# Routing in four groups and expert units of 128 pairs, in a decoder layer on 8 cores

## The chip, the cores and the metric

One Trainium2 chip, all 8 cores. Each core computes one of the eight sequences (2048 tokens, width 1024) by itself; there is no traffic between cores. The metric is the device time of the slowest core in microseconds (us). Three runs of the kernel before gave 1156.65, 1165.1 and 1220.44 us, median 1165.1.

## The reference

```python
u = _layer_norm(x) * (1.0 + scale1) + shift1
proj = u @ w_in[l]                       # 1024 -> 2560: q, k, v, g, p
...                                      # retention on q, k, v, g; causal pooling on p
mix = jnp.concatenate([ret_out, pool_out], axis=-1) @ w_out[l]
x = _layer_norm(ALPHA * x + gate1 * mix, ln1_w[l], ln1_b[l])
u2 = _layer_norm(x) * (1.0 + scale2) + shift2
y = _hier_moe(u2.reshape(B * S, D), ...)
x = _layer_norm(ALPHA * x + gate2 * y, ln2_w[l], ln2_b[l])

def _hier_moe(u, w_group, b_group, w_router, b_router, w1, w3, w2):
    gp = jax.nn.softmax((u @ w_group + b_group).astype(jnp.float32), axis=-1)      # (T, 4)
    g_prob, g_idx = lax.top_k(gp, 1)
    el = (u @ w_router + b_router).astype(jnp.float32).reshape(T, N_GROUPS, EXPERTS_PER_GROUP)
    sel = jnp.take_along_axis(el, g_idx[:, :, None], axis=1)[:, 0]                 # (T, 8)
    top_v, top_i = lax.top_k(sel, TOP_K_INNER)                                     # 2 of 8
    cw = g_prob * jax.nn.softmax(top_v, axis=-1)
    ...
    for grp in range(N_GROUPS):          # 4 groups of 8 experts, each 1024 -> 256 -> 1024
        h = jax.nn.silu(jnp.einsum('td,edf->tef', u, w1[grp])) * jnp.einsum('td,edf->tef', u, w3[grp])
        h = h * gates[:, grp, :, None]
        y = y + jnp.einsum('tef,efd->td', h, w2[grp])
```

A token takes two experts of one group, so a core has 4096 pairs of token and expert, and 32 experts share them unevenly. One expert's w1, w3 and w2 are 128 rows of 6144 float32, 3.15 MB in HBM, and are cast to bf16 (1.57 MB in SBUF) by the DMA that loads them.

## The kernel before

The kernel is written by hand with its own semaphores. Each engine has one program (`pe_prog`, `act_prog`, `dve_prog`, `pool_prog`, `sp_prog`), and the order of the lines in it is the order of its work. Direct and indirect DMAs with a cast or an index are issued by GpSimd (POOL) into one software queue, q0; plain loads and stores by SyncE (SP) into a hardware queue, q1.

**Mixing stage.** Conditioning, projections, retention and pooling run over 16 tiles of 128 tokens. SP loads x (`x_load`, L1510) and has little else to do there.

**Output stage.** For m = 0 to 16, TensorE does `out_proj(m+1)`, transposes the modulated tile u2 and multiplies it by the router (`u2_T`, L554; `logits`, L563). VectorE has per tile the residual sum (L1036), two layer norms (L1045, L1050, L1060, L1065) and `lg_add` (L1069); two inverse roots per tile are taken by POOL (`root`, L1332), and VectorE waits for both. POOL writes each u2 tile as bf16 rows to HBM (`u2d`, L1447), and `u2_in` waits until the buffer of two tiles ago has been written. Weights of the first experts are requested in between: three at m = 6, one each at m = 9 and 14, one after the last tile.

**Routing.** After the last tile, VectorE finds group, two experts and their shares for all tokens at once (L1126 to L1149), TensorE counts ranks (L598 to L603), VectorE turns ranks into places (L1152 to L1207), and one-hot matmuls (L609, operands by L1214, L1215 and POOL L1470) invert them into lists: for each of 94 tiles of 128 places the token (`gidx`), the result row (`sidx`) and the gate (`gslot`).

**Expert stage.** There are 47 units of 256 pairs (`CAP`): one for each of 32 experts and 15 for what is over 256. A unit s runs as: two indirect gathers of 128 token rows (L1480), 16 transposes (L624), 32 matmuls of 128x256 with the weights stationary (L638), SiLU (L841) and product (L1279), 8 matmuls of 128x512 (L651), two scalings by gate (L1264) and two indirect scatters into `ytok`, float32 rows of 4 KB (L1495). A scaling waits until the scatter that last used its buffer has landed. Seven weight slots are filled in the order of the units; the load for unit s + 7 (L1428, or L1430 for the 15) is issued when unit s has been computed. All of these DMAs are in POOL's queue. Indices out of range move no row.

```python
            for s in range(NU + 1):
                gather(s + NUG)
                if s:
                    for tt in range(2):
                        ...
                        pool.wait_ge(v_y, n + 1)
                        pool.indirect_dma_start(out=ytok, ...)
                    load_w(s - 1 + NSLOT)
```

**Last stage.** When all scatters have landed, POOL adds a token's first result into `acc` by 16 accumulating DMAs (L1501), SP loads the second (L1545), and VectorE does the sum and the last layer norm (L1288, L1297, L1302); SP stores.

## Time and profile before

| | us |
|---|---|
| median of the three runs | 1165.1 |
| the profiled execution | 1157.2 |
| its span, core 1, the slowest | 1155.6 |
| span of core 4 in the same execution | 1125.8 |
| span of core 6, the fastest | 1095.9 |

The profiled execution lies 1.6 us over the span of its slowest core and 7.9 us under the median. In the page of a core the engines' busy shares stand in 40 slices of the span; the row DMA is the mean busy share of its 16 DMA engines, and GB/s what they wrote, so a load that casts float32 to bf16 counts half of what it reads. "PEclk" is the granted TensorE clock. TensorE is busy for 65% of the span of core 1, VectorE for 50%, and the chain of work that ended last spends 36% of the span in DMA. All cores run the same instructions; how many rows of an indirect DMA are moved depends on each core's routing.

### The profile page before, as it was taken

What the parts mean: (1) busy time and instruction counts of PE and PEld (TensorE: products, weight loads), DVE (VectorE), ACT (ScalarE), POOL (GpSimd) and SP (SyncE); (2) the same over time, 40 slices, a digit from 0 to 9 for tenths busy, and PEclk for the clock granted to TensorE, in tenths of its full rate; (3) what the DMA queues carried; (4) which work ended last, traced back from release to release, by engine and by line L of the source; (5) the groups of instructions that cost most, each with busy time, mean ns of one, the idle gap of its engine ahead of it and who ended that gap; (6) DMA issues with size and microseconds to landing.
All of it is one profiled execution on the core that took longest, in us unless ns stands there. A gap on an engine that the chain in (4) does not pass through costs nothing.

```text
span 1155.6 us, 16502 instructions; the slowest of 8 cores (1095.9 to 1155.6 us)
## 1 busy us (share of the span) xinstructions
PE 746.3 (65%) x5308; PEld 506.3 (44%) x5308; DVE 582.9 (50%) x1111; ACT 299.9 (26%) x470; POOL 455.4 (39%) x468
## 2 busy tenths in 40 slices
PE   0255988899988794873449766667887688890000
PEld 0223645455544562552337445445655465570000
DVE  4144454656976864784624323223444344461777
ACT  2224644563434232330012111111121112110211
POOL 3212555433221441232544533434455465536232
PEclk9998998899998777875779887878888889895555
DMA  9996164130030368553046999999899998618994
GB/s 170 183 194 142 33 142 98 48 73 1 11 106 31 80 134 155 125 103 64 0 89 108 188 197 186 189 188 179 176 203 215 202 191 162 124 34 198 254 293 164
DMA packets 47058, 157.00 MB, mean 136 GB/s; under 512 B 19322, under 2 KB 20090, under 8 KB 39808
## 3 DMA queue, kind: packets, MB, share of 16 engines
q0 software_dynamic: 36032, 120.80, 54.9%
q1 hardware_dynamic: 10944, 35.14, 9.5%
q8 instruction: 46, 0.75, 0.3%
q14 instruction: 36, 0.29, 0.1%
HBM read 250.88 MB, written 61.87 MB: 271 GB/s over the span
## 4 chain that ended last, share of the span: by engine, by line
DMA 36%; PE 30%; DVE 13%; issue 10%; POOL 5%; ACT 3%; another core or an unknown queue 1%; DVEq 1%; POOLq 0%; SPq 0%; ACTq 0%
DMA ytok<-M 18%; DMA M<-u2d,M 6%; PE pp L369 6%; PE pp L638 5%; DMA M<-w_ada 5%; DMA M<-ytok 4%; PE pp L379 4%; PE pp L545 3%; DMA u2d<-M 3%; PE pp L563 2%; DVE M L1264 2%; PE pp L651 2%; PE pp L624 1%; DVE M L1288 1%; PE pp L395 1%
## 5 line engine op out<-in xcount | busy, mean ns | idle before, releaser
L638 PE MATMUL pp<-M 128*128 128x256 bf16 x1504 | 205.9, 301 | 9.6 <-issue 8.1
L638 PEld LDWEIGHTS pp<-M 128*128 128x128 bf16 x1504 | 160.6, 108 | 45.4 <-issue 14.0
L1495 POOL DMA_INDIRECT ytok<-M x94 | 95.1, 1011 | 207.0 <-DVE M L1264 181.6
L1264 DVE SCALAR_TENSOR_TENSOR M<-pp,M,G 128x1024 f32<-128x1024 f32 x94 | 116.7, 1279 | 117.7 <-DMA ytok<-M 110.5
L1332 POOL TENSOR_TENSOR RC<-RC 128x1 f32<-128x1 f32 x64 | 73.2, 1144 | 215.6 <-DVE RC L891 214.6
L624 PE MATMUL pp<-RC,M 128*128 128x128 bf16 x752 | 66.4, 254 | 98.1 <-DMA M<-u2d,M 87.4
L830 ACT ACTIVATE M<-pp 128x1024 bf16<-128x1024 bf16 x47 | 48.1, 1024 | 284.8 <-PE pp L624 228.8
L1480 POOL DMA_INDIRECT M<-u2d,M x94 | 96.6, 1027 | 32.5 <-issue 24.6
L624 PEld LDWEIGHTS pp<-RC,M 128*128 128x128 bf16 x752 | 57.3, 115 | 118.0 <-issue 114.4
L1279 DVE TENSOR_TENSOR M<-pp,M 128x512 bf16<-128x512 f32 x47 | 32.5, 691 | 143.4 <-PE pp L638 73.7
L369 PE MATMUL pp<-M 128*128 128x512 bf16 x384 | 100.8, 413 | 3.2 <-ACT M L688 3.2
L651 PE MATMUL pp<-M 128*128 128x512 bf16 x376 | 92.8, 386 | 6.3 <-issue 5.4
L1337 POOL TENSOR_TENSOR M<-M 128x512 bf16<-128x512 f32 x32 | 40.9, 1278 | 124.0 <-DVE M L928 123.0
L545 PE MATMUL pp<-M 128*128 128x512 bf16 x256 | 71.4, 442 | 1.9 <-DVE M L993 1.9
L379 PE MATMUL pp<-M 128*128 128x512 bf16 x256 | 62.2, 387 | 2.5 <-DMA M<-w_in 2.5
L369 PEld LDWEIGHTS pp<-M 128*128 128x128 bf16 x384 | 38.5, 104 | 47.1 <-issue 15.3
L841 ACT ACTIVATE M<-pp 128x512 f32<-128x512 f32 x47 | 28.0, 597 | 118.3 <-PE pp L638 90.7
L651 PEld LDWEIGHTS pp<-M 128*128 128x128 bf16 x376 | 36.8, 99 | 44.9 <-issue 12.8
L563 PE MATMUL pp<-RC,M 128*128 128x36 f32 x256 | 42.5, 337 | 17.6 <-ACT M L803 17.6
L923 DVE TENSOR_TENSOR M<-pp,M 128x512 f32<-128x512 f32 x32 | 21.8, 688 | 60.4 <-ACT M L695 59.3
L563 PEld LDWEIGHTS pp<-RC,M 128*128 128x128 f32 x256 | 41.6, 256 | 20.2 <-issue 20.2
L545 PEld LDWEIGHTS pp<-M 128*128 128x128 bf16 x256 | 28.7, 116 | 38.7 <-issue 19.9
(200 smaller groups left out, 1182.4 us busy)
## 6 DMA issues: line engine op xcount, KB each, us to landing
M<-w POOLq DMA_DIRECT2D x32, 1536.0 KB
M<-x SPq DMA_DIRECT2D x26, 512.0 KB, 4.2
M<-w_ada POOLq DMA_DIRECT2D x12, 1024.0 KB, 22.8
...
```

Source lines behind the costliest of these rows:

```text
L369: q = pe.matmul(pb(bk), lhsT=u[:, kc, ts], rhs=wsl[blk][:, kc, :], start=(kc == 0), stop=(kc == 7))
L379: q = pe.matmul(pb(bk), lhsT=wsl[which][:, kc, hsl[h]], rhs=u[:, kc, :], start=(kc == 0), stop=(kc == 7))
L545: q = pe.matmul(pb(2 * mp + hh), lhsT=cat[t][:, kc, :], rhs=wout[:, kc, hh * 512:(hh + 1) * 512], start=(kc == 0), stop=(kc == 7))
L563: q = pe.matmul(pb(bk)[:, 0:36], lhsT=u2f[t % 2][:, kc, :], rhs=wr_sb[:, kc, :], start=(kc == 0), stop=(kc == 7))
L624: q = pe.transpose(out=pbb(a)[:, (k % 4) * 256 + tt * 128:(k % 4) * 256 + (tt + 1) * 128], in_=ug[sl[tt]][:, k * 128:(k + 1) * 128], ident ...
L638: q = pe.matmul(pb(2 + a)[:, fc * 256:(fc + 1) * 256], lhsT=ws[sl][:, k, fc * 128:(fc + 1) * 128], rhs=uTg[s % 2][:, k, :], start=(k == 0) ...
L651: q = pe.matmul(pb(4 + 2 * tt + hh), lhsT=hT[s % 2][:, fc, tt * 128:(tt + 1) * 128], rhs=w2s[sl][:, fc, hh * 512:(hh + 1) * 512], start=(f ...
L830: act.activation(out=uTg[s % 2][:, 0:4, :], in_=pbb(0).rearrange("p (k t) -> p k t", k=4), func=AF.Copy).then_inc(a_uTg, 1)
L1264: dve.scalar_tensor_tensor(out=yst[n % 4], in0=pp(2 + tt), scalar=gslot[:, col:col + 1], in1=gate_b, op0=ALU.mult, op1=ALU.mult).then_inc( ...
L1332: pool.tensor_tensor(out=stat[:, c0 + 3:c0 + 4], in0=stat[:, c0 + 3:c0 + 4], in1=negh[:, 0:1], op=ALU.pow).then_inc(g_rs[kind], 1)
L1480: pool.indirect_dma_start(out=ug[b_], out_offset=None, in_=u2d, in_offset=bass.IndirectOffsetOnAxis(ap=gidx[:, col:col + 1], axis=0), boun ...
L1495: pool.indirect_dma_start(out=ytok, out_offset=bass.IndirectOffsetOnAxis(ap=sidx[:, col:col + 1], axis=0), in_=yst[n % 4], in_offset=None, ...
```

## The change

The experts' stage is laid out anew and the routing is spread out.

- Each expert gets one unit of 128 fixed places; 31 spare units of 128 places take the rest, so there are 63 units (`seq`: four experts, then a spare and an expert in turn, then three spares).
- Routing runs for four tiles at a time on VectorE and TensorE inside the loop of the output stage (`route_in`, `rank`, `route_out`; `routed` says after which tiles). After each group POOL scatters the bf16 rows, with gates and expert number behind each, into the fixed places in HBM (`xs`, rows of 2064 bytes), 8 indirect DMAs per group. ScalarE makes the bf16 rows (`u2r_copy`), SP writes them to `u2d`.
- The tables for the spare units (`counts`, `spares`, `places`, `one_hots`, `spare_rows`) are made by VectorE between the first four units of the experts' stage; POOL waits for all of them (`v_tab` 3) before its first spare.
- Weights have six slots in the order of the experts and a seventh for spares. A spare whose expert is still in a slot uses that one (an address read from a table); otherwise `reload(p)` loads 3.15 MB again. A reload with nothing to do is still issued, and its unit waits for it. An expert's slot is given to the expert six later after the spare that `held_to` names.
- Tokens are stationary and weights move: 8 matmuls of 128x512 for w1 and w3 together, product by rows, two transposes, 4 matmuls of 128x512.
- SP loads the fixed places and stores the fixed results (all 128 rows of each expert, used or not); POOL gathers and stores for the spares, and reloads weights.
- SP fills `xs` (8.5 MB) and the spares' part of `yd` (16.3 MB) with zeros during the mixing stage.
- In the last stage both results of a token are fetched by 32 indirect DMAs on POOL.

```diff
-CAP = 256
-NOV = 15
-NU = NE + NOV
-NHI = 96
-NSLOT = 7
-NUG = 4
+NSP = 31
+NU = NE + NSP
+NW = 6
+ROW = 516
+OOB = 1.0e6
...
+def wslot(i):
+    return 28672 + 12760 + i * 3072 if i < 3 else 16384 + (i - 3) * 3072
 
...
+        seq = [0, 1, 2, 3]
+        for p in range(28):
+            seq += [NE + p, 4 + p]
+        seq += [NE + 28, NE + 29, NE + 30]
+        at = {u: i for i, u in enumerate(seq)}
+        held_to = lambda e: at[NE + max(e - 1, min(e, 1))]
+        again = ((slice(0, 29), 6), (slice(29, 30), 3), (slice(30, 31), 4))
+        again_to = lambda p: 6 if p < 29 else p - 26
...
+            def rank(g):
+                pe.wait_ge(v_rc, g + 3)
+                bank(5)
+                ms = lambda n: Mb[:, n * 32:(n + 1) * 32]
+                pe.matmul(pb(5)[:, 0:128], lhsT=trib, rhs=Mb[:, g * 128:(g + 1) * 128], start=True, stop=False)
...
-                for u in second[m]:
-                    logits(u)
...
-                    bank_done[4 + 2 * tt] = bank_done[5 + 2 * tt] = (v_y, 2 * s + tt + 1)
+                    if m - 1 in routed:
+                        rank(routed[m - 1])
+                    if u:
+                        logits(u - 1)
+            logits(15)
+            rank(3)
...
+                    pe.wait_ge(d_fb[p % 3], 16 * (p // 3 + 1))
...
+                                                skip_runtime_bounds_check_because="spares() makes it the column of one of the seven weight buffers")
+                    rhs = lambda k: wall[:, bass.ds(offset[u] + k * 512, 512)]
+                if u % 2 == 0:
+                    pe.wait_ge(a_uTg, u // 2 + 1)
...
-            for s in range(NU + 1):
-                if s + 1 < NU:
-                    trans(s + 1)
-                if s < NU:
-                    stage1(s)
-                if s:
-                    stage2(s - 1)
+            for u in range(NU + 1):
+                if u < NU:
+                    stage1(u)
+                if u:
+                    h_T(u - 1)
+                if u + 1 < NU:
+                    if u == 3:
+                        stage2(u - 1)
+                        spare_list()
+                    trans(u + 1)
+                if u and u != 3:
+                    stage2(u - 1)
...
+            def u2r_copy(t):
+                act.wait_ge(v_u2, t + 1)
+                act.wait_ge(mm_o, min(t + 2, NT))
+                act.activation(out=u2r[t][:, 0:1024], in_=xn2[t % 2], func=AF.Copy).then_inc(a_u2r, 1)
...
+            def route_in(g):
...
+                if g:
+                    dve.wait_ge(v_gx, 3 * g)
+                nxt()
+                dve.tensor_reduce(out=gmax, in_=L4, axis=AX.X, op=ALU.max).then_inc(v_rt, 1)
+                nxt()
+                dve.tensor_tensor(out=g4(sh4), in0=L4, in1=c4(gmax, 4), op=ALU.subtract).then_inc(v_rt, 1)
+                rt_at["sh4", g] = rt[0]
...
+            def route_out(g):
+                ps = slice(128 * g, 128 * g + 128)
+                e4 = lambda ap_: ap_.unsqueeze(1).to_broadcast([128, 4, 32])
+                dve.wait_ge(mm_rank, g + 1)
+                nxt()
+                dve.tensor_scalar(out=tmpg, in0=pb(5)[:, 0:128], scalar1=128.0, scalar2=OOB, op0=ALU.is_ge, op1=ALU.mult).then_inc(v_rt, 1)
...
-                for u in second[m - 1] if m else []:
+                for u in second[m - 2] if m >= 2 else []:
...
+            def spares():
+                i31 = iota[:, 0:31].unsqueeze(2).to_broadcast([128, 31, 32])
+                b31 = lambda ap_: ap_.unsqueeze(1).to_broadcast([128, 31, 32])
+                ow, o2 = big1.rearrange("p (o e) -> p o e", o=31), big2.rearrange("p (o e) -> p o e", o=31)
+                nxt()
+                dve.tensor_tensor(out=ow, in0=i31, in1=b31(Qe), op=ALU.is_ge).then_inc(v_rt, 1)
...
+                dve.scalar_tensor_tensor(out=sp2[:, 0:31], in0=esp[:, 0:31], scalar=-1.0, in1=sp2[:, 0:31], op0=ALU.add, op1=ALU.max).then_inc(v_rt, 1)
+                nxt()
+                dve.tensor_tensor(out=sp3[:, 0:31], in0=sp2[:, 0:31], in1=iota[:, 0:31], op=ALU.is_ge).then_inc(v_rt, 1)
+                nxt()
+                dve.scalar_tensor_tensor(out=sp2[:, 0:31], in0=esp[:, 0:31], scalar=-3.0, in1=iota[:, 0:31], op0=ALU.add, op1=ALU.is_le).then_inc(v_rt, 1)
+                nxt()
+                dve.tensor_tensor(out=sp3[:, 0:31], in0=sp3[:, 0:31], in1=sp2[:, 0:31], op=ALU.mult).then_inc(v_rt, 1)
...
+                dve.tensor_scalar(out=sp3[:, 0:31], in0=esp[:, 0:31], scalar1=128.0, scalar2=pcol, op0=ALU.mult, op1=ALU.add).then_inc(v_rt, 1)
+                nxt()
+                dve.tensor_scalar(out=sp3[:, 0:31], in0=sp3[:, 0:31], scalar1=0.0, scalar2=None, op0=ALU.max).then_inc(v_rt, 1)
+                nxt()
+                dve.scalar_tensor_tensor(out=sp3[:, 0:31], in0=sp2[:, 0:31], scalar=OOB, in1=sp3[:, 0:31], op0=ALU.mult, op1=ALU.add).then_inc(v_rt, 1)
...
+                dve.tensor_copy(out=widx, in_=sp3[:, 0:31]).then_inc(v_tab, 1)
...
+            def gates(u):
+                if seq[u] < NE:
+                    dve.wait_ge(d_gf[seq[u] % 4], 16 * (seq[u] // 4 + 1))
+                    gx, eu = ugfx[seq[u] % 4], float(seq[u])
...
+                    gates(u)
...
+                if u == 0:
+                    counts()
+                if u:
+                    y_scale(u - 1)
+                if u == 1:
+                    spares()
+                if u == 2:
+                    places()
+                    one_hots(0, 2)
+                if u == 3:
+                    one_hots(2, 8)
+                    spare_rows()
...
+            def load_w(e):
...
+                if e >= NW:
+                    pool.wait_ge(mm_y, held_to(e - NW) + 1)
+                pool.dma_start(out=wflat[e % NW], in_=w123[e * 128:(e + 1) * 128, :]).then_inc(d_w[e % NW], 16)
+            def scatter(g):
+                pool.wait_ge(v_slot, g + 1)
+                pool.wait_ge(v_gx, 3 * g + 3)
+                pool.wait_ge(a_u2r, 4 * g + 4)
+                if g == 0:
+                    pool.wait_ge(d_z, 16 * (4 + NSP))
+                for n in range(4 * g, 4 * g + 4):
+                    for k in range(2):
+                        pool.indirect_dma_start(out=xs, out_offset=bass.IndirectOffsetOnAxis(ap=slot_i[:, k * 16 + n:k * 16 + n + 1], axis=0), in_=u2w[n], in_offset=None,
+                                                bounds_check=rg["bw"], oob_is_err=False).then_inc(d_sc, 16)
 
...
-                for u in second[m]:
-                    pool.wait_ge(v_u2, u + 1)
-                    pool.dma_start(out=u2d[u * 128:(u + 1) * 128, :], in_=xn2[u % 2]).then_inc(d_u2[u % 2], 16)
                 if m == 6:
                     pool.wait_ge(mm_roT, 16)
-                    for n in range(3):
-                        load_w(n)
-                if m in (9, 14):
-                    pool.wait_ge(mm_o, m - 1)
-                    load_w(3 if m == 9 else 4)
+                    pool.wait_ge(a_prev, 16)
+                    load_w(0)
+                if m in (9, 12):
+                    load_w(m // 3 - 2)
+                if m - 2 in routed:
+                    scatter(routed[m - 2])
+            pool.wait_ge(mm_u2T, NT)
+            pool.wait_ge(a_u2r, NT)
+            for i in range(3):
+                pool.memset(ugsw[i], 0.0).then_inc(g_ug, 1)
+            scatter(3)
...
+            pool.wait_ge(d_sc, 512)
...
-            load_w(5)
...
+            pool.wait_ge(d_u2, 256)
+            for e in (3, 4, 5):
+                load_w(e)
+            def gather(p):
+                if p >= 3:
...
+                pool.indirect_dma_start(out=ugsw[p % 3], out_offset=None, in_=u2d, in_offset=bass.IndirectOffsetOnAxis(ap=gidx[:, p:p + 1], axis=0),
...
+            def reload(p):
+                if p:
+                    pool.wait_ge(mm_y, at[NE + min(p - 1, 27)] + 1)
+                pool.indirect_dma_start(out=wflat[again_to(p)], out_offset=None, in_=w123, in_offset=bass.IndirectOffsetOnAxis(ap=widx[:, p:p + 1], axis=0),
+                                        bounds_check=rg["bw"], oob_is_err=False).then_inc(d_fb[p % 3], 16)
+            def spare_out(p):
+                pool.wait_ge(v_y, at[NE + p] + 1)
+                pool.indirect_dma_start(out=yd, out_offset=bass.IndirectOffsetOnAxis(ap=yidx[:, p:p + 1], axis=0), in_=yss[p % 2], in_offset=None,
+                                        bounds_check=rg["by"], oob_is_err=False).then_inc(d_ys[p % 2], 16)
...
+            pool.wait_ge(v_tab, 3)
+            pool.wait_ge(g_ug, 3)
+            reload(0)
+            for p in range(3):
+                gather(p)
+            for p in range(NSP):
+                if p + 1 < NSP:
+                    reload(p + 1)
+                if p + 3 < NSP:
+                    gather(p + 3)
+                for e in range(NE - NW):
+                    if held_to(e) == at[NE + p]:
+                        load_w(e + NW)
+                spare_out(p)
...
-                pool.dma_start(out=acc[n], in_=ytok[n * 128:(n + 1) * 128, :], accum_op=ALU.add).then_inc(d_acc[n // 4], 16)
-            for n in range(NT):
+                pool.indirect_dma_start(out=acc[n], out_offset=None, in_=yd, in_offset=bass.IndirectOffsetOnAxis(ap=slotF[:, n:n + 1], axis=0),
+                                        bounds_check=rg["by"], oob_is_err=True, compute_op=ALU.add).then_inc(d_acc[n // 4], 16)
+                if n >= 6:
+                    pool.wait_ge(v_add, n - 5)
+                pool.indirect_dma_start(out=yb_[n % 6], out_offset=None, in_=yd, in_offset=bass.IndirectOffsetOnAxis(ap=slotF[:, 16 + n:17 + n], axis=0),
+                                        bounds_check=rg["by"], oob_is_err=False).then_inc(d_yb[n % 6], 16)
+                if n >= 6:
+                    root(192 + (n - 6) * 4, 0, NT + n - 6)
...
+            zero = gate_b[:, 0:ROW].unsqueeze(1).to_broadcast([128, 8, ROW])
...
+                if t in (8, 9, 10, 11):
+                    sp.wait_ge(g_set, 2)
+                    sp.dma_start(out=xz[:, (t - 8) * 8:(t - 7) * 8, :], in_=zero).then_inc(d_z, 16)
+                if t > 8:
+                    for i in range(5 * (t - 9), min(5 * (t - 8), NSP)):
+                        sp.dma_start(out=yd[(NE + i) * 128:(NE + i + 1) * 128, :], in_=gate_b).then_inc(d_z, 16)
...
+            for g in range(4):
+                sp.wait_ge(v_gx, 3 * g + 3)
+                sp.wait_ge(a_u2r, 4 * g + 4)
+                for n in range(4 * g, 4 * g + 4):
+                    sp.dma_start(out=u2d[n * 128:(n + 1) * 128, :], in_=u2w[n]).then_inc(d_u2, 16)
...
+            def rows(e):
+                if e >= 4:
+                    sp.wait_ge(mm_uT, at[e - 4] + 1)
+                    sp.wait_ge(v_gate, 2 * at[e - 4] + 2)
+                sp.dma_start(out=ugfw[e % 4], in_=xs[e * 128:(e + 1) * 128, :]).then_inc(d_gf[e % 4], 16)
+            sp.wait_ge(d_sc, 512)
+            sp.wait_ge(mm_u2T, NT)
+            for e in range(4):
+                rows(e)
+            for e in range(NE):
+                if e + 4 < NE:
+                    rows(e + 4)
+                sp.wait_ge(v_y, at[e] + 1)
+                sp.dma_start(out=yd[e * 128:(e + 1) * 128, :], in_=ysf[e % 3]).then_inc(d_yf[e % 3], 16)
...
-                sp.dma_start(out=yb_[n % 6], in_=ytok[T + n * 128:T + (n + 1) * 128, :]).then_inc(d_yb[n % 6], 16)
```

## Rows read from the trace of the kernel before

**Rows 1.** The page of the slowest core: span; span in 40 slices

```profile
span 1155.6 us, 16502 instructions; the slowest of 8 cores (1095.9 to 1155.6 us)
DMA  9996164130030368553046999999899998618994
GB/s 170 183 194 142 33 142 98 48 73 1 11 106 31 80 134 155 125 103 64 0 89 108 188 197 186 189 188 179 176 203 215 202 191 162 124 34 198 254 293 164
```

**Rows 2.** Core 4, stretches: PE, PEld, DVE, ACT, POOL busy; clock, DMA share, GB/s

```profile
535.00:600.00 65.00, 29.19 (x178) 26.23 (x179) 32.47 (x68) 5.76 (x7) 28.59 (x29) 0.71 0.20 46
600.00:700.00 100.00, 66.00 (x512) 49.46 (x510) 34.58 (x37) 14.58 (x18) 43.53 (x45) 0.82 1.00 214
900.00:1000.00 100.00, 90.08 (x804) 69.75 (x803) 52.67 (x57) 23.28 (x29) 62.78 (x65) 0.98 0.78 142
1013.00:1126.00 113.00, 0.00 (x0) 0.00 (x0) 66.11 (x112) 19.45 (x33) 37.32 (x33) 0.50 0.84 232
```

**Rows 3.** Waits of core 4: us, times, longest

```profile
DVE M L1264 <- DMA ytok<-M: 138.1, 28, 8.9
```

**Rows 4.** The software DMA queue of two cores: packets, MB, share

```profile
core 6 of [0, 1, 2, 3, 4, 5, 6, 7], span 1095.9 us
q0 software_dynamic: 36032, 114.51, 54.9%
...
core 4 of [0, 1, 2, 3, 4, 5, 6, 7], span 1125.8 us
q0 software_dynamic: 36032, 120.80, 56.1%
```

**Rows 5.** Core 4: rows of u2 written (L1447), weight loads (L1428)

```profile
L1447 POOL DMA_DIRECT2D u2d<-M x16: 531/576/628, 381.9 to 514.2; - x16
DMA to landing us min/median/max: 2.9/3.0/30.1
...
L1428 POOL DMA_DIRECT2D M<-w x32: 537/618/638, 412.3 to 961.3; - x32
DMA to landing us min/median/max: 11.0/16.8/35.0
```

**Rows 6.** VectorE of core 4 in order of time: start, us, line

```profile
449.15 1.28 DVE L1060 SCALAR_TENSOR_TENSOR M<-M,RC 128x1024 f32<-128x1024 f32 x1 [13.14 <-DMA u2d<-M]
492.60 1.22 DVE L1036 SCALAR_TENSOR_TENSOR M<-M,pp 128x1024 f32<-128x1024 f32 x1 [1.16 <-PE pp L545]
500.77 1.22 DVE L1036 SCALAR_TENSOR_TENSOR M<-M,pp 128x1024 f32<-128x1024 f32 x1
...
521.47 0.20 DVE L1069 TENSOR_TENSOR M<-pp,RC 128x36 f32<-128x36 f32 x1 [6.58 <-PE pp L563]
548.06 0.17 DVE L1205 TENSOR_TENSOR M<-M 128x16 f32<-128x16 f32 x1
548.34 0.17 DVE L1207 TENSOR_TENSOR M<-M 128x16 f32<-128x16 f32 x1
580.11 0.17 DVE L1251 CAST M<-M 128x15 int32<-128x15 f32 x1
```

**Rows 7.** GpSimd of core 4 in order of time

```profile
583.97 1.00 POOL L1480 DMA_INDIRECT M<-u2d,M  x1 [0.30 <-issue]
585.28 1.00 POOL L1480 DMA_INDIRECT M<-u2d,M  x1 [0.30 <-issue]
605.32 0.64 POOL L1428 DMA_DIRECT2D M<-w  x1
```

**Rows 8.** TensorE of core 4 in order of time

```profile
904.52 3.66 PE L638 MATMUL pp<-M 128*128 128x256 bf16 x32
908.01 1.89 PE L651 MATMUL pp<-M 128*128 128x512 bf16 x8
910.15 1.05 PE L624 MATMUL pp<-RC,M 128*128 128x128 bf16 x16 [0.24 <-DMA M<-u2d,M]
```

**Rows 9.** Core 4: scatters of result rows (L1495)

```profile
L1495 POOL DMA_INDIRECT ytok<-M x94: 973/1003/1033, 603.0 to 1012.3; - x94
```

832 lines of the change are left out of this document (451 added, 381 removed).

## Prediction, made before the result was known

> **What bounds the kernel now.** I read the page in slices first [rows 1]. The row DMA stands at 9 tenths in the first 90 us, falls to 0 to 4 through most of the mixing stage, is 0 around 550 us, and from about 600 us, where the experts' stage begins, is at 9 or more until 1000 us. The time is that of the slowest core, and the cores differ in what they load, so I then read one core in stretches [rows 2]. I take core 4, because the change hits it hardest (below). Its 16 DMA engines are idle for 0.80 of 535 to 600 us (routing), and full (share 1.00) from 600 to 700; TensorE is busy for 66 of those 100 us. From 900 to 1000 us TensorE is busy for 90 and DMA for 0.78: the last loads have landed and computing catches up. The waits say the same from the consumer's side: VectorE's scaling waits 138.1 us for scatters that stand in POOL's queue behind weight loads [rows 3]. That can mean a full pipe or an unlucky order in it; the share of 1.00 says a full pipe.
>
> **What fills it is weights, and how many depends on the data.** I counted the reference's routing of its inputs per core: cores 0 to 7 have 5, 6, 7, 4, 6, 4, 2, 5 experts' excess units over 256 pairs. The byte counts bear this out: core 4 moves 120.80 MB in q0, core 6 114.51, a difference of 6.29 MB, and four loads of 1.57 MB are 6.29 [rows 4]. Core 4 is 29.9 us longer than core 6 for these four, **7.5 us a load**, a lower bound, since the others' traffic thins out while the slower core finishes. The upper bound is from the three loads issued together on core 4 at 412.3 us: the slowest lands 35.0 us later, 11.7 us a load; a u2 write behind them took 30.1 us instead of 3.0 [rows 5]. I take **9.0**. Core 4 loads 38 times (32 experts, 6 more), and six were in before 600.
>
> **The rest of the pipe.** From 600 to the landing of the last load (issued 961.3, median 16.8 to landing, so 978 [rows 5]) are 378 us for 32 loads; at 9.0 these are 288, which leaves 90 us for the 4096 gathered and 4096 scattered rows: **22 ns a pair**.
>
> **The change on the same count.** The same routing cut at 128 gives spare units in use 16, 18, 20, 17, 19, 17, 15, 21 on cores 0 to 7. The rule in `spares()` uses a slot only if the expert e of spare p has e - 3 <= p <= e - 1 (e = 0 or 1: p up to e); the spares of crowded neighbours come one behind another, run past that, and each then loads its own copy, even when the spare before had the same expert. Counted: **9, 12, 4, 7, 17, 0, 0, 11 reloads**. On core 4 expert 3 alone has 690 pairs and six reloads. Core 4 so loads 32 + 17 = 49 times against 38; core 1 44 against 38; core 5 32 against 36.
>
> Part by part, on core 4, against its span of 1125.8:
>
> *Loads.* 11 more x 9.0 = **+99** (82 to 129 with the bounds). They are on the path, as the pipe is full before and after. By the Trainium skill, "DMA: Bandwidth & Descriptors", Specifications, HBM gives a core some 358 GB/s; an estimate by that figure is 8.8 us for the 3.15 MB read, and +97 for this term.
>
> *Rows.* The fixed places are read and stored whole, 4096 of them, as many as all pairs were before; the spare units' 1803 pairs come on top: 1803 x 22 ns = **+40**; not below 0, nor above 60 if the padded rows cost more. That SP now issues two thirds of it takes nothing off the engines.
>
> *Start of the load stream.* Before, the last logits were in at 521.5, the first gather went out at 581 [rows 6, 7] and loads flowed from 600. After:
> - The wait of 13.1 us for the u2 write at 449 goes [rows 6]: -13. Late next is VectorE itself, which has a tile every 8.2 us (492.60 to 500.77) and hardly idles.
> - Routing of three groups now stands in that loop: some 33 operations each, at the 0.28 us from one small one to the next [rows 6] with the 128-element ones a little longer, 10 us a group, some 2 hidden in waits: +24.
> - Each group's 8 scatters hold POOL for 8 x 1.3 us [rows 7], and the roots of the next tile, for which VectorE waits, queue behind them; about half of 10.4 us is POOL's free time: +15 for three. Last logits at 521.5 - 13 + 24 + 15 = 547.
> - The fourth group is exposed: 12 + 18 small operations (9 us), rank matmuls (4), 8 scatters (10), landing and first row load (6): 576, when loads of experts 3 to 5 are issued; they fill the pipe to about 605.
> - The tables: `counts` 24, `spares` 28, `places` 11, `one_hots` 16 and `spare_rows` 8 operations. Some 65 small at 0.28 = 18; 20 wide ones of 500 to 1000 elements at up to 1.25 (a 1024-element one takes 1.22 [rows 6]) = 18; with units 0 to 3 between them, gates, products and four scalings, another 24: the lists stand 60 us after the first unit starts (582), at 642. Then gather, transposes, and the first spare until its second matmul, 14 us: load 6 is issued at 656. Before, the same point was 600: **+55** (30 to 75). In the gap only results of four units move.
>
> *Idle beforehand.* Zero fill, 24.8 MB, is in slices in which DMA stands at 0 to 6 tenths [rows 1]; the x loads stand behind it in SP's queue. Free cover, but a late x holds ScalarE: **+4** (0 to 15), with POOL's added memset.
>
> *Computing.* A unit of 256 took TensorE 3.66 + 1.89 + 1.05 = 6.6 us [rows 8], 47 of them 310. A unit of 128 takes 12 matmuls of 512 columns at 1.89/8 = 0.24 and ten transposes at 0.07: 3.6 us, 63 of them 225. So 85 us less of TensorE, hidden under the loads either way: **0**. VectorE scales 63 times instead of 94: also hidden.
>
> *End.* After the last load the units left are few, with three spares last, each behind a wait for a reload command; before, from 978 to the last scatter at 1012.3 [rows 9] were 34 us. The last stage moves the same bytes in 113 us at share 0.84 [rows 2]. By then most other cores are done, which gives something back: **-15** (-30 to +15) for both.
>
> Sum: 1125.8 + 99 + 40 + 55 + 4 - 15 = 1309. The same sum for core 1: 1155.6 + 6 x 9 + 1545 x 0.022 (34) + 55 + 4 - 15 = 1288. Core 4 becomes the slowest, core 1 close behind. The profiled execution lay 1.6 us over the slowest span, and the median 8 over that. I forecast **1305 us**: about the sum on an execution like the profiled one, and what the median adds I set against loads that find less company.
>
> **Rivals.**
> 1. *Half-empty pipe.* A reload stands behind the loads before it, the spare behind the reload, and the next loads are issued only when the spare is computed. If POOL issues late, the pipe drains once per spare. For: granted clock falls to 0.78 to 0.82 where TensorE waits [rows 2], so a unit is slower there. Against: one load of about 9 us is still queued when a reload lands, about the time of a spare and the next commands (10 to 14 us). A gap of 3 us over 17 spares and 1 over the rest adds 65: **1370**. It decides once spare plus commands exceed a load by 3 us.
> 2. *Faster: the scatter's place in the queue was the bound.* Results and rows leave POOL's queue for SP's; the 138.1 us of waits go, and if the pipe was full only because of such queueing, loads run at the lower bound and rows hide beside them. Core 4: 43 loads x 7.5 = 323 from 620 (tables quicker, more hidden), 943, a tail of 34 and 113 at the end: **1090 to 1110**. Against: share 1.00. The Trainium skill, "DMA: Bandwidth & Descriptors", "Issuing engines are not separate DMA queues", speaks against this rival too: DMAs of all issuers run on the same 16 engines. By that rule its time stays at the sum; the trace agrees, in that q0 alone fills the pipe [rows 2, 4].
> 3. *No difference.* The reloads are as counted, but loads cost 7.5 (+82), rows are free, the tables hide behind experts 3 to 5 (+15), and the uncontended end gives 50 back: **1175**.
>
> **Chances.** Forecast 0.70, half-empty pipe 0.14, no difference 0.08, faster 0.08. Forecast's own range by its bounds, the terms not all at one end: 1240 to 1360. To leave out no more than 2 in 10, I stretch it at both sides for the first rival and for fewer microseconds a load: 1225 to 1370. Faster than before by over 2% (about what a measurement of this kernel can tell from no change): 0.08; within 2%: 0.08; slower: 0.84.
>
> **What would show it.** q0 of core 4 should hold 49 weight loads, of core 5 32; the span of core 6 should lie 100 us and more under that of core 4, where it lay 29.9 under. DMA share should be near 1 from the first spare to the last load, with a hole of 40 to 50 us before it. Gaps of DMA at each spare would be rival 1. A core with no reloads that is not 30 us or more faster in the experts' stage would show that the loads are not the price; cores 5 and 6 well under 1080 would favour the second rival. A start of loads before 620 would make the start term wrong.

## The result, and the profile after

The changed kernel takes **1409.3 us** (median of 10 runs, 1393.37 to 1418.78) against 1165.03 (10 runs); the ratio is **1.2088** [1.2019, 1.2158]. Slower was right; 1305 was 104 us too low and the range ended at 1370. The profiled execution took 1407.07 us. Spans of cores 0 to 7: 1330.3, 1355.6, 1290.8, 1301.1, 1405.5, 1246.2, 1231.7, 1340.2. Core 4 is the slowest, as forecast, but cores 5 and 6, which load no expert twice, also became slower by over 130 us. Executions in which one die is granted a lower clock than the other are left out of every ratio with an interval and of the 25 further executions named next.

Core 4's 1125.8 us before [rows 4] is the time of a single execution. In 25 further executions of the kernel before, core 4 took 1129.7 to 1160.4 us, so up to 35 us of its growth below can be a low base.

The page of core 4 after: slices, DMA queue, and two groups of instructions (busy us, mean ns | idle us before them and what ended it).

```profile
DMA  8999998330213057165399898989898877812993
q0 software_dynamic: 26784, 132.94, 48.3%
L672 PE MATMUL pp<-M 128*128 128x512 bf16 (+1 forms) x504 | 173.0, 503 | 310.4 <-DMA M<-w,M 282.3
L1711 POOL DMA_INDIRECT M<-w,M x31 | 31.8, 1026 | 525.6 <-PE pp L699 445.2
```

q0 moves 132.94 MB where it moved 120.80 [rows 4]; core 6 moves 102.19. The difference of the two cores, 30.75 MB, is 17 loads of 1.573 MB (26.7) and the 4 KB result rows of 981 more pairs in spares (4.0); what these pairs gather more, they scatter less into fixed places. The reloads were counted right. The last two lines are new: TensorE waits 282 us for reloaded weights, and POOL's reload commands wait 445 us for the second matmuls of a spare. Each waits for the other.

Two lines cut core 4 into stages: SP's first x load of the second pass marks the end of the mixing stage, VectorE's last addition to the logits the end of the output stage. Before, then after (instructions, ns min/median/max, first and last start in us):

```profile
L1534 SPq DMA_DIRECT2D M<-x x16: 327/328/431, 312.9 to 484.6; - x16
```

```profile
L1786 SPq DMA_DIRECT2D M<-x x16: 327/328/432, 349.6 to 537.1; - x16
L1152 DVE TENSOR_TENSOR M<-pp,RC x16: 184/196/197, 445.3 to 588.8; 128x36 f32<-128x36 f32 x16
L1658 POOL DMA_DIRECT2D M<-w x32: 547/599/626, 443.9 to 1220.4; - x32
L1716 POOL DMA_INDIRECT yd<-M x31: 983/1022/1028, 696.9 to 1293.0; - x31
```

With load 6 (the first behind the tables) at 695.9 and the points before [rows 5, 6, 7, 9], the 279.7 us by which core 4's span grew are:

| stage of core 4 | before | after | more | forecast |
|---|---|---|---|---|
| mixing, to x loads of 2nd pass | 312.9 | 349.6 | +36.7 | +4 |
| output, to last logits | 208.6 | 239.2 | +30.6 | +26 |
| routing, to restart of the loads | 83.8 | 107.1 | +23.3 | +29 |
| stream, to the last load command | 356.0 | 524.5 | +168.5 | +139 |
| to the last scatter | 51.0 | 72.6 | +21.6 | -15, with the next |
| last stage | 113.5 | 112.5 | -1.0 | |

The last column splits the prediction's own terms: its start term of 55 is 26 to the last logits and 29 behind them. These two stages are together 1 us off (53.9 for 55). The 97 us missed are mixing (33), stream (30) and end (36), less what these two came out under.

One pair of units, a fixed and a spare one, from the timeline of POOL and of TensorE in the reload phase (start, duration, then idle time before it and its releaser):

```profile
1017.75 1.02 POOL L1711 DMA_INDIRECT M<-w,M  x1 [19.87 <-PE pp L699]
1020.10 0.60 POOL L1658 DMA_DIRECT2D M<-w  x1
1042.98 1.03 POOL L1711 DMA_INDIRECT M<-w,M  x1 [20.96 <-PE pp L699]
1031.95 3.57 PE L672 MATMUL pp<-M 128*128 x8 [14.98 <-DMA M<-w,M]
1037.55 1.89 PE L672 MATMUL pp<-M 128*128 128x512 bf16 x8
1040.92 1.29 PE L699 MATMUL pp<-M 128*128 x4 [0.92 <-ACT M L922]
```

The reload is commanded at 1017.75, the next fixed load behind it at 1020.10, and TensorE starts on the reloaded weights at 1031.95. Then 11.0 us pass, in which the spare's first matmul, the fixed unit's and the spare's second run, until POOL gives the next reload (1042.98). When the fixed load lands shows a view of the four of them from 1000 to 1110 us:

```profile
L1658 POOL DMA_DIRECT2D M<-w x4: 599/599/604, 1020.1 to 1093.1; - x4
DMA to landing us min/median/max: 16.9/17.8/19.9
```

17.8 us after its command is 1038: for the 5 us until 1043 no weights are in the queue. The pair takes 25.2 us for two loads. The engines are not idle for all of these 5 us, as SP's rows move in them. Stretches of core 4, from the hole and from the pairs without a reload (busy us of each engine; then granted clock, DMA share, GB/s):

```profile
1038.00:1043.00 5.00, 3.29 (x21) 1.49 (x19) 2.49 (x5) 1.58 (x3) 0.02 (x1) 1.00 0.77 272
1130.00:1220.00 90.00, 56.05 (x264) 25.07 (x264) 28.27 (x54) 13.55 (x30) 21.96 (x25) 0.75 0.77 156
```

Where no reload is left, POOL's commands still come 14.35 us apart for one load:

```profile
1143.81 1.02 POOL L1711 DMA_INDIRECT M<-w,M  x1 [11.50 <-PE pp L699]
1158.16 1.03 POOL L1711 DMA_INDIRECT M<-w,M  x1 [10.09 <-PE pp L699]
```

### The profile page after: what moved, and what is told of

It reads as the page before. It is cut to its first block, busy times and chain, and to the rows that moved or that the text cites. A ratio compares the mean times of both kernels' runs of the same rounds, so it can differ in the third digit from the quotient of the medians.

```text
span 1405.5 us, 15898 instructions; the slowest of 8 cores (1231.7 to 1405.5 us)
## 1 busy us (share of the span) xinstructions
PE 691.6 (49%) x4054; PEld 381.4 (27%) x4054; DVE 576.8 (41%) x1336; ACT 312.0 (22%) x556; POOL 373.0 (27%) x370
## 3 DMA queue, kind: packets, MB, share of 16 engines
q0 software_dynamic: 26784, 132.94, 48.3%
## 4 chain that ended last, share of the span: by engine, by line
PE 34%; DMA 31%; issue 13%; DVE 12%; POOL 5%; ACT 4%; DVEq 1%; POOLq 0%; ACTq 0%; another core or an unknown queue 0%; SPq 0%
DMA M<-w,M 17%; PE pp L672 11%; PE pp L699 5%; DMA M<-w_ada 5%; DMA M<-yd,M 4%; PE pp L377 4%; DMA M<-x 3%; PE pp L387 3%; PE pp L553 2%; POOL RC L1566 2%; PE pp L571 1%; PE pp L637 1%; ACT M L922 1%; DVE M L1133 1%; DVE M L1148 1%
## 5 line engine op out<-in xcount | busy, mean ns | idle before, releaser
L672 PE MATMUL pp<-M 128*128 128x512 bf16 (+1 forms) x504 | 173.0, 503 | 310.4 <-DMA M<-w,M 282.3
L1500 DVE TENSOR_TENSOR M<-pp,M 128x256 bf16<-128x256 f32 x63 | 26.8, 425 | 396.7 <-ACT M L917 396.5
L1711 POOL DMA_INDIRECT M<-w,M x31 | 31.8, 1026 | 525.6 <-PE pp L699 445.2
L672 PEld LDWEIGHTS pp<-M 128*128 128x128 bf16 x504 | 55.1, 112 | 408.5 <-issue 386.4
L917 ACT ACTIVATE M<-pp 128x256 f32<-128x256 f32 x63 | 24.2, 384 | 565.8 <-PE pp L672 565.7
L1490 DVE SCALAR_TENSOR_TENSOR M<-pp,RC,G 128x1024 f32<-128x1024 f32 x63 | 80.9, 1284 | 76.0 <-PE pp L699 76.0
L377 PE MATMUL pp<-M 128*128 128x512 bf16 x384 | 103.5, 421 | 3.2 <-ACT M L753 3.2
L699 PE MATMUL pp<-M 128*128 128x512 bf16 (+1 forms) x252 | 78.7, 399 | 38.7 <-ACT M L922 35.9
L553 PE MATMUL pp<-M 128*128 128x512 bf16 x256 | 70.7, 439 | 1.9 <-DVE M L1076 1.9
L637 PE MATMUL pp<-RC,M 128*128 128x128 bf16 x504 | 48.5, 252 | 36.7 <-DMA M<-xs 28.3
L387 PE MATMUL pp<-M 128*128 128x512 bf16 x256 | 64.4, 397 | 2.8 <-DMA M<-w_in 2.8
L377 PEld LDWEIGHTS pp<-M 128*128 128x128 bf16 x384 | 39.2, 106 | 48.8 <-issue 18.0
L637 PEld LDWEIGHTS pp<-RC,M 128*128 128x128 bf16 x504 | 40.2, 117 | 37.9 <-issue 37.8
L699 PEld LDWEIGHTS pp<-M 128*128 128x128 bf16 x252 | 23.1, 100 | 80.3 <-issue 75.2
L562 PE MATMUL pp<-RC,M 128*128 128x128 f32 x128 | 22.1, 330 | 38.0 <-DVE M L1148 38.0
```

The costliest lines, as they stand in the source:

```text
L377: q = pe.matmul(pb(bk), lhsT=u[:, kc, ts], rhs=wsl[blk][:, kc, :], start=(kc == 0), stop=(kc == 7))
L387: q = pe.matmul(pb(bk), lhsT=wsl[which][:, kc, hsl[h]], rhs=u[:, kc, :], start=(kc == 0), stop=(kc == 7))
L553: q = pe.matmul(pb(2 * mp + hh), lhsT=cat[t][:, kc, :], rhs=wout[:, kc, hh * 512:(hh + 1) * 512], start=(kc == 0), stop=(kc == 7))
L637: q = pe.transpose(out=pbb(bk)[:, k * 128:(k + 1) * 128], in_=rows[:, k * 128:(k + 1) * 128], identity=identb)
L672: q = pe.matmul(pb(bk), lhsT=uTg[u % 2][:, k, :], rhs=rhs(k), start=(k == 0), stop=(k == 7))
L699: q = pe.matmul(pb(2 * mp + hh), lhsT=hT[u % 2][:, c, :], rhs=rhs(c, hh), start=(c == 0), stop=(c == 1))
```

## The experiments

**Theory.** The command for the next reload waits for the spare, the spare for its reload (even an empty one), the next fixed load stands behind both: this chain, not the bytes alone, sets a pair of units, on all cores. The fill adds some 30 us by its place among the x loads. **Rival.** The DMA engines are full, and loads simply cost more than forecast.

### Reloads emptied, commands removed

```diff
...
+ dve.tensor_scalar(out=sp3[:, 0:31], in0=sp3[:, 0:31], scalar1=OOB, scalar2=None, op0=ALU.max)   # emptied
...
- reload(p + 1); pe.wait_ge(d_fb[p % 3], 16 * (p // 3 + 1))                                       # removed
```

> Left out: the second copies of weights (all row numbers of the reloads are out of bounds, so the commands are issued and move nothing). Weights of reloading spares are then the wrong ones. A pair of one fixed unit and one spare takes 24.5 us on core 4 while it reloads and 14.5 later. Theory 1, a chain of command, reload and spare sets the pair: the 17 pairs fall to 14.5 and core 4 to 1405 - 170 = 1235, like cores 5 and 6 (1246, 1232), which stay. Theory 2, full DMA engines at the 9.0 us a load of the prediction: 1405 - 153 = 1252. Either way all cores should lie within 25 us of one another; the spares' command chain is not touched.

> Left out: the reload commands themselves and TensorE's wait for them; spares that need a second copy compute with the wrong weights. Beside the run with empty reloads it shows what the command and the wait alone cost. Theory 1, half-empty pipe by the chain: cores 5 and 6, which load no weight twice, still need a pair every 14 us because a reload command (even an empty one) stands in the queue behind a weight load and the next load is issued only when the spare is done; without it they fall by 3 to 5 us a pair over 28 pairs, 85 to 140 us, to 1090 to 1160. Theory 2, the DMA engines are full: cores 5 and 6 stay within 20 us of 1246 and 1232, as they move the same bytes. DMA share of cores 5 and 6 from 700 to 1000 us (0.78 to 0.86): near 1 by theory 1, as now by theory 2.

Emptied: core 4 at 1257.1, all cores at 1237.6 to 1259.4. Without the weights core 4 gains 148.4 us, **8.7 us a reload**, near the forecast's 9.0 and under theory 1's 10. Removed: 1160.0 to 1180.9, core 4 at 1179.8, core 5 at 1179.8, core 6 at 1160.0. The commands and their waits alone cost **57 to 86 us on every core**, and q0 moved the same in both (106.2 MB on core 4, 102.2 on core 6). These are single runs, and both leave out the second copies of weights. Core 4 from 700 to 1000 us, changed kernel, emptied, removed (stretch; busy us of each engine; granted clock, DMA share, GB/s):

```profile
700.00:1000.00 300.00, 109.52 (x528) 48.60 (x528) 56.32 (x108) 26.99 (x60) 44.45 (x49) 0.66 0.90 188
```

```profile
700.00:1000.00 300.00, 170.95 (x817) 77.87 (x832) 88.87 (x171) 42.00 (x95) 70.22 (x77) 0.76 0.85 188
```

```profile
700.00:1000.00 300.00, 195.58 (x934) 82.70 (x951) 98.92 (x195) 48.98 (x107) 56.99 (x66) 0.88 1.01 209
```

The share is 0.90, 0.85 and 1.01: only without the chain is the pipe full. The rival falls for cores 5 and 6, whose share rises from 0.82 and 0.81 to 1.01; it explains most of core 4's reload phase, where 0.90 is nearly full. The chain is not all either: without the commands cores 5 and 6 still take 67 and 64 us more than in the kernel before.

### The order of two commands

```diff
             for p in range(NSP):
+                load_w(e + NW)            # under its two conditions
                 if p + 1 < NSP: reload(p + 1)
                 if p + 3 < NSP: gather(p + 3)
-                load_w(e + NW)
                 ...
```

The load goes ahead of the reload, and so of the gather between them.

> Only the order of two commands on POOL after each spare: the next fixed unit's load ahead of the next reload, and not behind it. No bytes and no buffers change. Theory 1, the chain of reload and spare sets the pair: the reload now waits for one more weight load in the queue, so a spare comes later by up to one load; core 4, with 17 reloads, rises by 60 to 150 us, and cores 5 and 6, whose reloads are empty but stand in the same queue, rise too, by 60 to 200. Theory 2, the engines are full and order in the queue is free: all cores within 15 us of the changed kernel (1405, 1246, 1232).

Core 4 1592.9 (+187), core 5 1488.5 (+242), core 6 1463.8 (+232). One run; no byte and no buffer changed. Full engines can't give that. The loss is beyond even theory 1's 150 and 200: a pair now takes 31.85 us.

```profile
1022.04 0.58 POOL L1658 DMA_DIRECT2D M<-w  x1 [25.45 <-PE pp L699]
1022.92 1.03 POOL L1711 DMA_INDIRECT M<-w,M  x1 [0.31 <-issue]
1053.89 0.57 POOL L1658 DMA_DIRECT2D M<-w  x1 [27.32 <-PE pp L699]
```

The reload lands only when the load commanded 0.9 us ahead of it is through, so both are serial with the spare. From 1000 to 1110 us the loads land 11.4 us after their commands and the reloads 19.0, where in the changed kernel the loads took 17.8 and the reloads 11.8 (medians):

```profile
L1711 POOL DMA_INDIRECT M<-w,M x3: 1027/1027/1041, 1022.9 to 1087.6; - x3
DMA to landing us min/median/max: 17.6/19.0/19.7
```

The Trainium skill, "DMA: Bandwidth & Descriptors", Queues, rings and completion order, says that each DMA engine consumes the descriptors of a ring in their order, though a later one's write may finish before an earlier one's. By the first half of that rule what is commanded second is taken up second, and these landings agree.

### Two reload buffers

```diff
-NW = 6
+NW = 5
-        again_to = lambda p: 6 if p < 29 else p - 26
+        again_to = lambda p: 5 + p % 2
-                    pool.wait_ge(mm_y, at[NE + min(p - 1, 27)] + 1)
+                    pool.wait_ge(mm_y, at[NE + p - 2] + 1)
...
-                    reload(p + 1)
+                    reload(p + 2)
```

> Five weight buffers for fixed units and two for reloads in turn (six and one in the changed kernel); reload p then waits for spare p-2 and not p-1. No bytes change: 17 reloads on core 4. What the runs so far say: core 4 takes 1405; 1257 with empty reloads; 1180 without the commands; cores 5 and 6 1246, 1232 fall to 1180, 1160 without the commands. Theory 1, the chain of spare, command, next spare is what the commands cost (77 us on every core): with two buffers it is broken, and all cores fall by 50 to 77 us: cores 5 and 6 to 1165 to 1195, core 4 to 1330 to 1350, the time to about 1340. Theory 2, the commands cost their own time on POOL and in the queue wherever they wait: no more than 15 us on any core. Against theory 1: with one fixed buffer less, the load of a fixed unit has only two pairs of lead instead of three; if that binds, cores 5 and 6 rise.

1345.5 us (1336.86 to 1353.95), ratio 1.1643 [1.1568, 1.1717]: core 4 1340.4 (-65), core 5 1204.9 (-41), core 6 1201.7 (-30). The chain is a good part of the time on core 4, where the share rises to 0.98:

```profile
700.00:1000.00 300.00, 131.30 (x540) 55.58 (x550) 57.93 (x112) 29.59 (x63) 45.95 (x51) 0.70 0.98 189
```

Its last load command to last scatter fell from 72.6 to 47.5 us, below the 51.0 of before, so the missed end was the chain too. Cores 5 and 6 gained less than the 50 expected; that it is the fixed buffer that they lost was not tested by itself. Cores 4 and 6 now differ by 138.7 us: 8.2 us a reload, an upper bound, since core 4 also moves 981 more pairs in spares.

### Second loads skipped

```diff
...
+ # no load where the spare before reloaded the same expert (one buffer)
+ dve.tensor_tensor(out=sp1[:, 0:28], in0=esp[:, 1:29], in1=esp[:, 0:28], op=ALU.is_equal)
...
```

> A spare whose expert is the one that the spare before it reloaded does not load it again: counted from the routing, cores 0 to 7 then reload 6, 6, 3, 6, 8, 0, 0, 5 times instead of 9, 12, 4, 7, 17, 0, 0, 11; three small operations more in the tables; the commands stay. Theory 1 (chain, 10 us a reload): core 4 at 1405 - 90 = 1315, core 1 at 1356 - 60 = 1296, core 7 at 1340 - 60 = 1280, cores 5 and 6 unchanged; time about 1318. Theory 2 (9.0 us a load, full engines): core 4 at 1324. The copies counted once, rather than the units, would so be a third of the loss; a core 4 above 1350 would say that the reloads are not the price.

> Five buffers and two for reloads, and no second load where the buffer of the spare two before already holds the expert: reloads on cores 0 to 7 are 9, 9, 4, 7, 13, 0, 0, 9 instead of 9, 12, 4, 7, 17, 0, 0, 11. The fill as in the changed kernel. With 8.1 us a reload (cores 4 and 6 with two buffers: 1340.4 - 1201.7 = 138.7 over 17): core 4 at 1340 - 32 = 1308, core 1 at 1307 - 24 = 1283, the time about 1312, ratio 1.135. If other cores' traffic sets the price, less than 20 us off the 1345.5.

Skipping alone: 1324.7 us, ratio 1.1449 [1.1366, 1.1532], core 4 1319.3: 9 loads fewer save 86.2 us, **9.6 each**; core 1 gains 41 by six fewer, 6.8 each. With two buffers: 1309.9, ratio 1.1308 [1.1211, 1.1404], core 4 1305.4: 4 fewer save 35.0, 8.8 each. Core 4 came out as expected both times. Core 1 did not: 1314.6 for 1296, and 1294.3 for 1283; the price of a reload there is lower than core 4's, and why stays open.

### Rows of the spares

> The kernel without reload commands (core 4 1179.8, core 6 1160.0, DMA share 1.01 from 700 to 1010 us), and in it no row of a spare unit is gathered or scattered: the commands stay, all their row numbers are out of bounds. Left out are so 1803 gathered and 1803 scattered rows on core 4. The prediction's price, 22 ns a pair on a full pipe, gives -40 on core 4 (1140). Rival 1, rows fit beside weights at the rate of their bytes alone, 6.1 KB a pair against 3.15 MB read a load at 9 us: 18 ns a pair or less, -32 or less. Rival 2, with the pipe full the spare's rows are the costly ones, as each row is a descriptor of its own: more than 60.

Core 4 from 1179.8 to 1138.4: 41.4 us for 1803 pairs, **23 ns a pair**. This is one run, made where the pipe is full (share 1.01); in the changed kernel itself the price of a row was not measured.

### Routing and scatters moved

```diff
-                if m - 2 in routed: scatter(routed[m - 2])         # in both, no such scatter is issued
...
-        routed = {7: 0, 10: 1, 14: 2, 18: 3}                       # the second only
+        routed = {}                                                 # with rank, exps, route_in, route_out of all four behind
...
+            for g in range(4): scatter(g)                           # both, behind the last tile
```

> Only POOL's scatters of groups 0 to 2 are moved, behind the last tile of the output stage; routing on VectorE stays where it is. Core 4 took 144.9 us from the first weight load to the last logits (109.2 before on the same core), and from the last logits to load 6 107. Theory 1, POOL's 10.3 us a group hold the roots for which VectorE waits: the 144.9 falls by 12 to 20; theory 2, VectorE's routing is the price and the scatters stand in POOL's free time: it falls by less than 5. Behind it 24 more scatters at 1.3 us are exposed, less what fits beside the routing of the last group: 107 becomes 130 to 138. So the time rises by 8 to 30 us by either.

> Routing of all four groups and their scatters behind the last logits, as one block: the output stage has nothing of routing in it. First load to last logits on core 4: 144.9 in the changed kernel, 109.2 in the kernel before. Theory 1, routing and scatters are the whole of the 36 us: 108 to 116. Theory 2, something else in that stage became slower (the wider u2 rows, their copies on ScalarE, waits for the next output projection): 125 or more. Behind the last logits three groups of some 10 us on VectorE are exposed with their scatters beside them: 107 becomes 137 to 150, so core 4 within 15 us of 1405 by theory 1, and 15 to 35 above it by theory 2.

Second x loads and logits, scatters moved first, all routing moved second:

```profile
L1785 SPq DMA_DIRECT2D M<-x x16: 327/328/432, 345.2 to 527.7; - x16
L1152 DVE TENSOR_TENSOR M<-pp,RC x16: 185/196/197, 440.1 to 574.9; 128x36 f32<-128x36 f32 x16
```

```profile
L1791 SPq DMA_DIRECT2D M<-x x16: 327/328/432, 353.6 to 524.0; - x16
L1154 DVE TENSOR_TENSOR M<-pp,RC x16: 185/196/197, 448.3 to 562.3; 128x36 f32<-128x36 f32 x16
```

The output stage takes 229.7 us without the scatters and 208.7 without any routing, where it took 208.6 before: routing is all of the 30.6, with 9.5 of it POOL's scatters (forecast 15) and 21 VectorE's (forecast 24); the 13 that the wait for u2 was to give back did not show. That wait is gone without routing too, but there VectorE's residual sum waits 20.1 us for TensorE in this stage, where it waited 9.7 before. The expectations measured the stage from the first weight load, by which it shrank from 144.9 to 136.2 and 115.4; the gain of the scatters so lay below the 12 of theory 1, and the second value is theory 1's. The times, one run each: 1401.3 and 1417.1. Scatters behind the stage cost nothing in all; the rise of 8 to 30 us did not come, for they ran beside the last group's routing and ended at 610 in both kernels. Routing behind the stage loses 42.8 us from last logits to first row load and gains 30.5: by these stages grouping is worth some 12 us, and it is not where the time went.

### The fill

```diff
+ # the kernel before, with the fill alone
+ if t in (8, 9, 10, 11): sp.dma_start(out=xz[:, (t - 8) * 8:(t - 7) * 8, :], in_=zero)
+ if t > 8: sp.dma_start(out=z2[i * 128:(i + 1) * 128, :], in_=gate_b)   # 31 of them
```

> The kernel before with the fill alone: the same 35 writes of 24.8 MB from a zeroed gate_b between the same x loads, the memset of gate_b, and ScalarE's wait for the fill ahead of the first gate row; nothing reads what is written. Theory 1, the fill holds up the mixing stage by the x loads behind and beside it: first weight load on core 4 from 412.3 to 436 to 448, and the time rises by 24 to 34 us (ratio 1.021 to 1.029). Theory 2, the fill fits in the idle slices, and the mixing stage of the changed kernel is longer for another reason: under 10 us, ratio under 1.009.

1185.0 us against 1153.9, ratio **1.0251** [1.0214, 1.0288]: about 29 us, theory 1. Its first weight load went out at 456.2 and so behind theory 1's 436 to 448, but its first x loads already ran 8 us late (82.5 for 74.7), before any fill was commanded. Its second x loads on core 4 begin at 356.8:

```profile
L1548 SPq DMA_DIRECT2D M<-x x16: 327/328/432, 356.8 to 530.4; - x16
```

Core 4 from 100 to 260 us, before and changed, with the x loads of the first pass in each:

```profile
100.00:260.00 160.00, 136.33 (x1126) 83.05 (x1125) 86.92 (x243) 83.81 (x145) 79.54 (x78) 0.95 0.34 75
L1510 SPq DMA_DIRECT2D M<-x x10: 327/328/328, 74.7 to 220.2; - x10
DMA to landing us min/median/max: 3.5/4.1/12.4
```

```profile
100.00:260.00 160.00, 112.63 (x917) 67.56 (x916) 68.33 (x180) 67.47 (x117) 65.65 (x65) 0.85 0.93 217
L1754 SPq DMA_DIRECT2D M<-x x10: 328/333/14488, 81.5 to 256.9; - x10
DMA to landing us min/median/max: 4.3/11.3/38.3
```

The fill turned a share of 0.34 into 0.93, and an x load lands in 11.3 us instead of 4.1. It held up more than SP's queue: from 100 to 350 us ScalarE waits 10.1 us for x, and TensorE 14.9 for `w_ada` weights, which are in POOL's queue (0 and 2.9 before). Part of the delay is so the full pipe, and not the queue alone.

In the changed kernel the fill was then moved three times, to behind the last x load of the first pass: from a constant tile; from a zero array in DRAM; and from that array with the 16.3 MB of `yd` spread, two writes behind each x load of the second pass. ScalarE's wait for the whole fill ahead of its first gate row was dropped with it. In the changed kernel that row came at 308.7 and the last fill command, landing some 21 us later, at 257.3, so this wait cost nothing there.

> Only the place of the fill changes: the 24.8 MB that are written ahead into xs and yd go out behind the last x load of the first pass (at 257 us on core 4) and not between the x loads; the source is a constant tile, since gate_b is overwritten later. Theory 1, the fill delayed the mixing stage (x loads stood behind it in SP's queue and beside it in the DMA engines): the first weight load, at 443.9 us on core 4, comes back to 412 to 420, and core 4 ends 25 to 32 us earlier, near 1376 instead of 1405. Theory 2, the mixing stage became longer for another reason: first weight load within 5 us of 443.9, time unchanged. Theory 3, the fill costs the same wherever it stands: the first weight load is early but the last logits (588.8) are not, and the time falls by less than 10 us.

> The fill once more behind the first pass, now in 12 writes from a zero array in DRAM with chunks of 12 to 16 KB per descriptor, where the first try wrote chunks of 512 bytes: that one held SP's queue (its second x loads began at 453 us and not at 350) and was slower by 109 us, so it told nothing on theory 1. Theory 1, the place costs 29 us (what the fill alone cost the kernel before, ratio 1.0251): first weight load near 412 to 420, ratio to before 1.2088 - 0.025 = 1.18, 1370 to 1380. Rival, behind the first pass it still delays the second x loads or the first weight loads: ratio above 1.195.

> The fill a third time: the 8.5 MB of xs in four writes behind the last x load of the first pass, the 16.3 MB of yd in 31 writes of 0.5 MB, two behind each x load of the second pass, from a zero array in DRAM. The whole of it in one piece behind the first pass was slower by 55 us on core 4, since the second x loads waited in SP's queue behind it (x load 1 to 6 held the queue 86 us). Theory 1, the fill costs only where something waits behind it: the first pass's gain of 20 to 33 us stays and little is lost, core 4 at 1375 to 1390. Theory 2, two writes between x loads are already too many for the tile's time of about 9 us: the stage from the first x load of the second pass to the last (349.6 to 537.1 on core 4) grows by 20 or more, and core 4 ends at 1395 to 1430. Theory 3, the bytes cost 29 us in any place: 1405 within 8.

1514.0 (ratio 1.301), 1460.0, and **1382.4** (ratio 1.197 [1.1895, 1.2046]). The first missed its expectation by 138 us, the second by 80 to 90. What SP did, first and second try (the queue's own time on its commands):

```profile
230.79 129.10 SPq L1769 DMA_DIRECT2D xs<-RC  x4
359.94 87.89 SPq L1771 DMA_DIRECT2D yd<-RC  x31
453.08 1.16 SPq L1783 DMA_DIRECT2D M<-x  x2
```

```profile
223.72 9.72 SPq L1753 DMA_DIRECT2D M<-x  x2
238.07 49.95 SPq L1771 DMA_DIRECT2D yd<-zero  x8
361.91 85.91 SPq L1783 DMA_DIRECT2D M<-x  x6
```

In the first SP was held for 217 us by its own fill commands, and in the second each of six x loads still held it some 14 us. The first pass had gained (its last x load went out before 234 us instead of at 256.9), and the second lost more. Spread, the gain stays: the second x loads begin at 317.8, near the 312.9 of the kernel before, and the output stage takes 240.3 as in the changed kernel:

```profile
L1782 SPq DMA_DIRECT2D M<-x x16: 333/334/622, 317.8 to 505.2; - x16
L1151 DVE TENSOR_TENSOR M<-pp,RC x16: 185/196/198, 413.5 to 558.1; 128x36 f32<-128x36 f32 x16
```

So 32 us of mixing were the fill's place and its pace, not its bytes. The whole kernel gained 39 us in the profiled execution and some 14 by the ratios, whose intervals overlap: the stage is settled, the size for the whole is not.

### All together

> Three edits together: the fill from DRAM behind the first pass (-29 expected), five buffers and two for reloads (-60 measured alone), and no second load where the buffer of the spare two before already holds the expert: 13 reloads on core 4 and not 17 (-32 at 8 us, the difference of cores 4 and 6 with two buffers over 17), 9 on cores 0, 1 and 7. Sum: 1405 - 121 = 1284, ratio 1.11; if the three overlap, because a later stage takes up what an earlier one gives, 1300 to 1325. It would not beat the kernel before by either.

> The changed kernel as it is, for a comparison on the same chip with the run beside it: ratio to before 1.20 to 1.22.

> The spread fill, the two reload buffers and the skipped second loads together. Measured alone against the changed kernel's 1405.5 on core 4: the spread fill 1366.2 (-39; by the ratios 1.197 against 1.209, -14 us), the other two 1305.4 (-100). If they act in separate stages they add: 1305 - 14 to 39 = 1266 to 1291 on core 4, ratio 1.10 to 1.12. If a later stage takes up what the mixing stage gives: within 8 us of 1310, ratio 1.13.

With the DRAM fill as one block the three edits gave 1364.3 (ratio 1.1784 [1.1696, 1.1873]), 80 over the sum of parts; its second x loads took 237.9 us where the changed kernel's took 187.5, the fault of the fill again. With the spread fill **1287.6** (six runs, 1268.55 to 1299.13; no interval can be given), beside 1405.6 for the changed kernel and 1170.4 for the one before on the same chip: ratio 1.10, at the lower edge of what the sum of parts gave. No version that leaves nothing out beats the kernel before.

## Why the prediction was wrong

**Loads, +99: right in size.** 17 reloads on core 4 as counted (though five and not six of them are expert 3's: its 562 pairs over 128 fill five spares); a load costs 8.2 to 9.6 us there in four comparisons. The estimate of 8.8 from the HBM limit of the Trainium skill ("DMA: Bandwidth & Descriptors", Specifications) lies in that range. Two supports were weaker than they looked. The term says that loads are on the path because the pipe is full; the share was 0.90, and the reloads stood on the path by the chain. And the "lower bound" of 7.5 came from one execution: in the 25 further ones core 4 was 31 to 69 us longer than core 6, 7.9 to 17 a load, so that 9.0 was in part luck.

**Rows, +40: right.** 41 measured, on a full pipe.

**Start of the load stream, +55: near, in part by luck.** Output stage +30.6 for 26, of which 9.5 for 15, 21 for 24, and nothing for the 13 given back; last logits to load 6 took 107.1 us for 109 (547 to 656). Units' start to finished lists: 613.5 to 674.8, 61 us for 60. The loads restarted at 696 and not at 656 for the 37 us of mixing, which the term left to the next step, and 5 more of output stage. Before, they restarted at 605.3 [rows 7] and not at 600.

**Idle beforehand, +4 (0 to 15): wrong, +37.** The step said that zero fill fits into slices in which DMA stands at 0 to 6 tenths. But it was issued between the x loads in one stretch from 108 to 258 us, where it filled the pipe (0.93); every later x load stood behind it in SP's queue, and `w_ada` loads of POOL's queue came late too. The fill alone cost 29 us in the kernel before. The prediction named SP's queue, and priced it and the memset at 4. Of the 37, some 7 are not the fill's: the first x loads went out at 81.5 and not 74.7, ahead of its first command, as in five of the eleven runs with this mixing stage, in which the second x loads begin at 340.6 to 353.9.

**The end, -15 (-30 to +15): wrong, +21.** The last three spares each stand behind a command for a reload; 72.6 us became 47.5 with a second buffer. The last stage, whose fetches are new, came out 1 us shorter: of the 15 that idle cores were to give back nothing shows.

**The full pipe (rival 1 at 0.14): the step that failed most.** It argued that a load is still queued when a reload lands, about the time of a spare and its commands. A load is queued then, but it lands some 6 us later, and the next command comes 11.0 us later: for 5 us no weights are queued. SP's rows fill part of that, and over a pair of 25.2 us the engines idle for a tenth, 2.5 us, near the 3 that the rival set. Where nothing is reloaded, the empty command still ties each load to a pair of 14.35 us at a share of 0.77: 3.3 us idle, where the rival set 1. So its mechanism was right. That its price of 65 is also what the second buffer gave back on core 4 is chance, as that run also took a buffer from the fixed units. (The clock of 0.78 that it names stands in no row; rows 2 have 0.71 and 0.82.) Stream (30) and the 21 by which the end grew are this rival's, the fill's 33 come on top, and the last 15 are what idle cores did not give back. The low base of core 4 leaves open how these sizes would look against another execution.

**What would show it.** 49 and 32 loads: yes. Core 6 100 us and more under core 4: yes, 173.8. DMA share near 1 from the first spare: no, 0.90, and 0.82 on core 5. "A core with no reloads that is not 30 us or more faster in the experts' stage" came true: on core 5 first row load or gather to last scatter took 532 us after 414. By the prediction's words loads would then not be the price; the runs say that they are one part of it, beside the chain. Rivals 2 and 3 fell.
